# adaLN modulation on VectorE, summed over partitions by matmuls, with a new weave of DeltaNet and FoX's projections

**Profiler page.** One profiled execution on the slowest core, in us unless ns is written; L12 is line 12 of the kernel. 1 busy time (PEld: TensorE's weight loads), 2 busy tenths in 40 slices (PEclk: granted clock), 3 DMA queues, 4 the chain that ended last, 5 costly groups with the idle time before them and its releaser, 6 DMA issues. The chain is left out here.

```text
span 2172.1 us, 23919 instructions
## 1 busy us (share of the span) xinstructions
PE 1742.9 (80%) x6788; PEld 1122.4 (52%) x6788; DVE 1431.1 (66%) x3407; ACT 558.1 (26%) x1222; POOL 1191.0 (55%) x1060
## 2 busy tenths in 40 slices
PE   7999999976878798787899868857777766777775
PEld 7888888864555475555666636522223322222222
DVE  0523322037788878888878787877677768677675
ACT  1522221021355427512333031121111111112111
POOL 2000000007656577566577667667777776777775
PEclk8999999988989899898999989989988997889988
DMA  8443234429989798788899999999999998999996
GB/s 295 130 139 119 79 117 136 146 87 355 399 280 330 281 407 316 250 299 275 294 409 394 408 326 404 379 344 366 368 358 365 382 366 333 371 368 371 360 380 242
DMA packets 178360, 653.16 MB, mean 301 GB/s; under 512 B 20096, under 2 KB 20304, under 8 KB 177504
## 3 DMA queue, kind: packets, MB, share of 16 engines
q0 software_dynamic: 148112, 541.77, 66.9%
q1 hardware_dynamic: 29952, 109.20, 14.5%
q10 hardware_dynamic: 208, 1.08, 0.1%
HBM read 649.84 MB, written 2.10 MB: 300 GB/s over the span
## 5 line engine op out<-in xcount | busy, mean ns | idle before, releaser
L1767 PE MATMUL PS<-pool_e,diag 128*128 128x512 f32 x1408 | 752.6, 677 | 324.9 <-DVE diag L1327 320.2
L589 POOL DMA_INDIRECT pool_e<-in_peer_u,idx x384 | 479.3, 1248 | 742.5 <-DVE idx L1306 473.2
L1767 PEld LDWEIGHTS PS<-pool_e,diag 128*128 128x128 f32 x1408 | 281.3, 212 | 710.2 <-issue 365.3
L589 POOL DMA_INDIRECT pool_e<-in_peer_v,idx x448 | 480.7, 1073 | 155.9 <-issue 125.6
L1350 DVE SCALAR_TENSOR_TENSOR pool_e<-pool_e,H 128x1024 f32<-128x1024 f32 x384 | 469.4, 1223 | 109.9 <-DMA pool_e<-in_peer_u,idx 97.9
L1481 PE MATMUL PS<-hT,ring 128*128 128x256 f32 x1792 | 407.1, 386 | 3.3 <-ACT hT L881 3.3
L1481 PEld LDWEIGHTS PS<-hT,ring 128*128 128x128 f32 x1792 | 348.3, 195 | 76.2 <-issue 29.7
L903 ACT ACTIVATE acts<-dots 128x1 f32<-128x1 f32 x256 | 51.4, 203 | 608.6 <-DVE pool_e L1350 299.6
L1327 DVE TENSOR_SCALAR diag<-ident,acts,wts 128x128 f32<-128x128 f32 x416 | 140.9, 345 | 3.7 <-ACT acts L909 3.6
L1350 DVE SCALAR_TENSOR_TENSOR gT<-gT,H 128x1024 f32<-128x1024 f32 x64 | 78.4, 1225 | 78.3 <-DMA gT<-in_peer_u,idx 77.1
L909 ACT ACT_TABLE_LOAD x59 | 75.7, 1283 | 184.5 <-DVE pool_e L1350 184.4
(11 more groups left out here) (323 smaller groups left out, 1907.0 us busy)
## 6 DMA issues: line engine op xcount, KB each, us to landing
ring<-in_w_tiles SPq DMA_DIRECT2D x200, 512.0 KB, 4.5
pool_e<-in_peer_v,idx POOLq DMA_INDIRECT x448, 6.3
pool_e<-in_peer_u,idx POOLq DMA_INDIRECT x384, 6.5
hT<-in_x_cols SPq DMA_DIRECT2D x2, 1024.0 KB, 8.3
mods<-in_ada_rows POOLq DMA_DIRECT2D x1, 2048.0 KB, 11.5
out_x<-X SPq DMA_DIRECT2D x4, 512.0 KB, 6.5
scores<-in_gain_rows POOLq DMA_DIRECT2D x1, 1536.0 KB, 15.9
X<-in_x_rows POOLq DMA_DIRECT2D x1, 1024.0 KB, 19.1
```

The source lines that it names most:

```text
L589: pool.indirect_dma_start(out=slot, out_offset=None, in_=table, in_offset=bass.IndirectOffsetOnAxis(ap=idx_sb[p][:, k:k + 1], axis=0),).th ...
L1767: ins = pe.matmul(PS[:, BANK_Y + half, :], diag[:, tile, :], rows[:, half * S:(half + 1) * S], start=False, stop=False, skip_group_check=True)
```

**Timings so far.**

- time, median of 3 runs: 2175.07 us (2172.28 to 2176.78)
- profiled execution, span: 2172.1 us
- TensorE matmul busy: 1742.9 us (80%)
- VectorE busy: 1431.1 us (66%)
- ScalarE busy: 558.1 us (26%)
- GpSimd busy: 1191.0 us (55%)

**Reference program.**

```python
mod = jax.nn.silu(c) @ w_ada[l] + b_ada[l]            # (1, 1024) @ (1024, 6144)
sh1, sc1, gt1, sh2, sc2, gt2 = [m[:, None, :] for m in jnp.split(mod, 6, axis=-1)]
h = rms_norm(x, g_pre_mix[l]) * (1.0 + sc1) + sh1
proj = h @ w_in[l]
...
ya = forgetting_attention(fq, fk, fv, log_f) @ fox_w_o[l]
...
qkv = causal_short_conv(jnp.concatenate([gq, gk, gv], axis=-1), conv_w[l])
...
ob = rms_norm(gated_delta_rule(q_b, k_b, v_b, g_dec, beta), gdn_norm_w[l]) * jax.nn.silu(gz)
yb = ob @ gdn_w_o[l]
...
mix = (gate_a * ya + gate_b * yb) @ w_out[l]
x = x + gt1 * rms_norm(mix, g_post_mix[l])
h2 = rms_norm(x, g_pre_ffn[l]) * (1.0 + sc2) + sh2
y2 = peer(h2, peer_w_query[l], peer_keys1[l], peer_keys2[l], peer_u[l], peer_v[l])
x = x + gt2 * rms_norm(y2, g_post_ffn[l])
```

**Modification.** The modulation leaves TensorE's 128-column matmuls. VectorE now takes the 12 blocks of four weight tiles in slices of 128x512 (one k of four tiles), multiplies each by silu(c) of that k as a scalar of each partition and adds them into two running sums; two matmuls with a matrix of ones then add the two sums over the partitions into the bank where the block's result stood before. The row blocks' weights leave the ring and are loaded into H2, at fixed places of the weight stream, and their slices stand, two at a time, behind stages of the first half's convolutions, projections and mixing. The column blocks alternate between the ring and H2. The sum of squares of x moves ahead of the first column block. FoX's projections no longer stand before attention and DeltaNet: 14 of the DeltaNet stages are woven with them, and the others with attention. The broadcast loads of the modulation rows, gains and x rows wait until the column blocks are done. The loops over the weight stream are written out.

```diff
@@ -67,7 +67,23 @@
 N_W = W_Q + N_Q
-USES = list(range(N_W)) + list(range(W_CONV, W_ROW)) + list(range(W_MIX, N_W))
+PASS = list(range(W_CONV, W_ROW)) + list(range(W_MIX, N_W))
+USES = PASS + PASS
+N_ADA_COL = N_COL // 4
+N_ADA = N_ADA_COL + N_ROW // 4
+ROW_LOADS = {4: 4, 9: 5, 15: 6, 20: 7, 26: 8, 31: 9, 36: 10, 42: 11}
+ROW_PIECES = {
+    ("conv", 1): 4, ("conv", 2): 4, ("conv", 3): 4, ("conv", 4): 4,
+    ("conv", 7): 5, ("conv", 8): 5, ("conv", 9): 5, ("conv", 10): 5,
+    ("gz", 1): 6, ("gz", 2): 6, ("gz", 3): 6, ("fq", 0): 6,
+    ("fq", 2): 7, ("fq", 3): 7, ("fk", 0): 7, ("fk", 1): 7,
+    ("fv", 0): 8, ("fv", 1): 8, ("fv", 2): 8, ("fv", 3): 8,
+    ("ga", 0): 9, ("gb", 0): 9, ("yab", 0): 9, ("ga", 1): 9,
+    ("ga", 2): 10, ("gb", 2): 10, ("yab", 2): 10, ("ga", 3): 10,
+    ("ga", 4): 11, ("gb", 4): 11, ("yab", 4): 11, ("ga", 5): 11,
+}
@@ -96,13 +112,16 @@
 def first_stages(u):
-    out = [(("norm", u), 3.4), (("small", u), 3.4)]
+    out = [(("norm", u), 3.4), (("normed", u), 0.0), (("small", u), 3.4)]
     convs = [(("conv", u, c), 3.4) for c in range(N_CONV)]
     out += [(("unit", u, j), 0.9) for j in range(4)]
-    out += [((w, u, c), 3.4) for w in ("fq", "fk", "fv") for c in range(4)]
-    return out + [(("cols", u), 0.2)]
+    return out
+def fox_stages(u):
+    return [((w, u, c), 3.4) for w in ("fq", "fk", "fv") for c in range(4)]
@@ -119,11 +138,6 @@
-def mod_stages():
-    return [(("row", c), 6.8) for c in range(N_ROW // 4)]
 def added_by_pe(n):
@@ -152,19 +166,40 @@
     order = []
+    gone_pieces = [0] * N_ADA
+    def pieces(b, n):
+        for _ in range(n):
+            order.append(("piece", b, gone_pieces[b]))
+            gone_pieces[b] += 1
             order.extend([("pe",) + stage, ("post",) + stage])
-    now([(("ada_col", c), 0) for c in range(N_COL // 4)])
-    now(first_stages(0))
-    now(woven(woven(attention_stages(0), deltanet_stages(0)), mod_stages()))
+            b = ROW_PIECES.get((stage[0],) + stage[2:])
+            if b is not None:
+                pieces(b, 2)
+                if gone_pieces[b] == KD:
+                    order.extend([("pe", "row", b - N_ADA_COL), ("post", "row", b - N_ADA_COL)])
+    pieces(0, KD)
+    order.append(("pe", "norm", 0))
+    pieces(1, KD)
+    order.extend([("pe", "ada_col", 0), ("post", "ada_col", 0)])
+    pieces(2, KD)
+    order.extend([("post", "norm", 0), ("pe", "ada_col", 1), ("post", "ada_col", 1)])
+    pieces(3, KD)
+    order.extend([("pe", "ada_col", 2), ("post", "ada_col", 2), ("pe", "ada_col", 3), ("post", "ada_col", 3)])
+    now(first_stages(0)[1:] + [(("cols", 0), 0.2)])
+    deltanet = deltanet_stages(0)
+    now(woven(deltanet[:14], fox_stages(0)))
+    now(woven(deltanet[14:], attention_stages(0)))
     last = last_stages(0)
-    front = (last[cut:] + first_stages(1) + attention_stages(1)
+    front = (last[cut:] + first_stages(1) + fox_stages(1) + [(("cols", 1), 0.2)] + attention_stages(1)
              + [(stage, max(cost, 2.2)) for stage, cost in deltanet_stages(1)] + last_stages(1))
...
@@ -339,10 +374,11 @@
-        silu_cb = Vr[:, HT:NT, :].rearrange("p a (k m) -> p (a k) m", m=P)
         grow = scores0[:, 0:12, :].rearrange("p (a b) k -> p a (b k)", a=3)
+        ada_in = (ring_t, H2)
+        ada_sum = ((scores0[:, 12:14, :].rearrange("p a b -> p (a b)"), scores0[:, 14:16, :].rearrange("p a b -> p (a b)")),
+                   (diag[:, :, :].rearrange("p a b -> p (a b)"), work[:, :, :].rearrange("p a b -> p (a b)")))
         vec_sum = (H2[:, NT - 1, :], scores0[:, 0:4, :].rearrange("p a b -> p (a b)"))
...
@@ -464,6 +501,9 @@
+        def ada_job(b):
+            return ("ada_col", b) if b < N_ADA_COL else ("row", b - N_ADA_COL)
         def wait_v_used(eng, n):
@@ -491,31 +531,41 @@
             sp.dma_start(silu_c[:, :], c_cols).then_inc(c_landed, 16)
-            for s in range(RING):
-                sp.dma_start(ring_t[:, s, :], w_tiles[s]).then_inc(w_landed[s], 16)
+            def ada_tiles(b):
+                col = b < N_ADA_COL
+                base = W_COL + 4 * b if col else W_ROW + 4 * (b - N_ADA_COL)
+                for s in range(4):
+                    if col and b % 2 == 0:
+                        sp.dma_start(ring_t[:, s, :], w_tiles[base + s]).then_inc(w_landed[s], 16)
+                    else:
+                        sp.dma_start(H2[:, s, :], w_tiles[base + s]).then_inc(ada_landed[s], 16)
+            def weight(use):
+                s = use % RING
+                sp.dma_start(ring_t[:, s, :], w_tiles[USES[use]]).then_inc(w_landed[s], 16)
+            ada_tiles(0)
             sp.dma_start(hT[:, :, :], x_cols[0]).then_inc(xc_landed, 16)
-            sp.dma_start(keys[:, :, :], keys_t).then_inc(keys_landed, 16)
-            def tile(r, s, back):
-                sp.wait_ge(w_used, r * RING + (s + 1 - RING))
-                sp.dma_start(ring_t[:, s, :],
-                             w_tiles[bass.ds(r * RING + (s - back), 1)].rearrange("o p m -> (o p) m")
-                             ).then_inc(w_landed[s], 16)
-            with sp.Fori(1, N_W // RING) as r:
-                for s in range(RING):
-                    tile(r, s, 0)
-            wait_full(sp, ("qy", 0, N_Q // 2 - 1))
-            sp.dma_start(hT[:, :, :], x_cols[1]).then_inc(xc_landed, 16)
-            again = N_W + (W_ROW - W_CONV)
-            with sp.Fori(N_W // RING, again // RING) as r:
-                for s in range(RING):
-                    tile(r, s, N_W - W_CONV)
-            with sp.Fori(again // RING, len(USES) // RING) as r:
-                for s in range(RING):
-                    tile(r, s, again - W_MIX)
+            ada_tiles(1)
+            sp.wait_ge(ada_done, KD)
+            ada_tiles(2)
+            sp.wait_ge(ada_done, 2 * KD)
+            ada_tiles(3)
+            sp.wait_ge(ada_done, 3 * KD)
+            for use in range(len(USES)):
+                if use < len(PASS) and use in ROW_LOADS:
+                    sp.wait_ge(ada_done, ROW_LOADS[use] * KD)
+                    ada_tiles(ROW_LOADS[use])
+                if use == RING:
+                    sp.dma_start(keys[:, :, :], keys_t).then_inc(keys_landed, 16)
+                if use == len(PASS):
+                    wait_full(sp, ("qy", 0, N_Q // 2 - 1))
+                    sp.dma_start(hT[:, :, :], x_cols[1]).then_inc(xc_landed, 16)
+                if use >= RING:
+                    sp.wait_ge(w_used, use + 1 - RING)
+                weight(use)
             for i in range(NT):
@@ -579,6 +629,7 @@
+            pool.wait_ge(mod_cols, 2)
             pool.dma_start(mods[:, :, :].rearrange("p a b -> p (a b)"),
@@ -660,11 +711,7 @@
             act.activation(silu_c[:, :], silu_c[:, :], ACT.Silu).then_inc(silu_ready, 1)
-            act.wait_ge(silu_ready, 1)
             act.wait_ge(base_ready, 1)
-            for k in range(KD):
-                ins = act.mul(silu_cb[:, k, :], ones[:, :], silu_c[:, k:k + 1])
-            ins.then_inc(silub_ready, 1)
@@ -677,6 +724,7 @@
+            def normed(u):
                 act.wait_ge(mod_cols, 2)
...
@@ -997,11 +1045,35 @@
+            def piece(b, k):
+                n = b * KD + k
+                src = ada_in[0 if b < N_ADA_COL and b % 2 == 0 else 1][:, 0:4, k * P:(k + 1) * P]
+                if k == 0:
+                    for s in range(4):
+                        if b < N_ADA_COL and b % 2 == 0:
+                            dve.wait_ge(w_landed[s], 16 * (b // 2 + 1))
+                        else:
+                            dve.wait_ge(ada_landed[s], 16 * (b // 2 + 1 if b < N_ADA_COL else b - 1))
+                    if b == 0:
+                        dve.wait_ge(silu_ready, 1)
+                    if b >= 2:
+                        wait_full(dve, ada_job(b - 2))
+                to = ada_sum[b % 2][k % 2].rearrange("p (j m) -> p j m", j=4)
+                if k < 2:
+                    ins = dve.tensor_scalar(to, src, silu_c[:, k:k + 1], None, ALU.mult)
+                else:
+                    dve.wait_ge(ada_done, n - 1)
+                    ins = dve.scalar_tensor_tensor(out=to, in0=src, scalar=silu_c[:, k:k + 1], in1=to,
+                                                   op0=ALU.mult, op1=ALU.add)
+                ins.then_inc(ada_done, 1)
             def ada_col(c):
                 for j in range(4):
-                    ins = dve.scalar_tensor_tensor(out=diag[:, j, :], in0=bank(("ada_col", c))[:, j * P:(j + 1) * P],
+                    ins = dve.scalar_tensor_tensor(out=pool_e[:, c, j * P:(j + 1) * P], in0=bank(("ada_col", c))[:, j * P:(j + 1) * P],
                                                    scalar=1.0, in1=ident[:, :], op0=ALU.mult, op1=ALU.mult,
...
@@ -1422,9 +1495,9 @@
                 use = n_w[0]
-                assert USES[use] == n and (use >= N_W) == (u == 1)
+                assert USES[use] == n and (use >= len(PASS)) == (u == 1)
                 n_w[0] += 1
-                pe.wait_ge(w_landed[use % RING], 16 * (use // RING + 1))
```

(28 more changed lines are left out.)

**Effect.** Run time went down by 0.73%.

| | time before | time after | ratio | 95% interval |
|---|---|---|---|---|
| first measurement | 2173.7 us | 2162.0 us | 0.9927 | 0.9900 to 0.9953 |
| once more, on another chip | 2180.5 us | 2153.1 us | 0.9881 | 0.9849 to 0.9914 |

The change makes the kernel faster, by 12 us and by 27 us. The forecast was 53 us. The ratios and intervals are those on record; the quotients of the two medians are 0.9946 and 0.9874. The two intervals overlap from 0.9900 to 0.9914, so a fall of some 19 to 22 us fits both measurements. The profiled execution of the kernel after has a span of 2160.5 us, that of the kernel before 2172.1 us.

What follows compares the result with a forecast made beforehand. The prediction took TensorE to bound the kernel until the experts start at about 480 us. Start 16 us plus rows 47 us minus 10 us given back made 53 us saved, 2122 us, with a range of 2108 to 2142 us.

Steps and rivals of the forecast that it cites:

- VectorE's slices fit into its idle time: Rows, before the experts: VectorE's 64 slices (44 us) fit into its idle time, and no bytes are added.
- the 10 us set for what is given back: Before the experts: 8 us for TensorE waits left without filler, 2 us for loads colliding with the first convolution weights.
- Start, forecast 16 us: Up to the small projection: it starts near 40 us instead of about 56 us, 28 us of it for loads.
- the other three terms: Start, after the loads: last block's eight slices 5.5 us, two matmuls 2 us, diagonal sums and first normalised column about 4 us.
- Rows, forecast 47 us: Row blocks: 63.6 us of row matmuls go, sixteen 512-column matmuls of 16.4 us come instead, 47 us saved.
- its worst case: Slices delay evictions 1.4 us at some 40 stages, TensorE gets the lower clock: 65 us or more back, 2187 us; slower 0.03.
- The 2 us for loads that collide with the first convolution weights: Given back: broadcast loads and row weights now collide with the first convolution weights, 2 us.
- What TensorE saves brings the experts forward: Until the experts start at about 480 us: TensorE bounds the kernel, so its savings bring the whole expert stage forward.
- The new weave: DeltaNet and attention: projections cover DeltaNet's first stages, the rest has no filler for TensorE's waits; 8 us given back.

**Why the prediction was right in direction and wrong in size.**

The forecast was 2122 us, 53 us less than before; measured were 12 us less and, on another chip, 27 us less. The first expert gather, which both kernels must reach before their second and longer stage, came at 465.9 us instead of 488.9 us, 23.0 us earlier. So 30 us of the forecast's 53 us were lost ahead of that gather. The stage behind it took 1683.2 us before. In the first profile of the changed kernel it took 1694.6 us and in the second 1684.9 us: the further 11 us of the first measurement did not come again, and what they were stays open.

**Main cause.** What failed is the step that VectorE's slices fit into its idle time, together with the 10 us set for what is given back: of what the start and the rows saved, 32 us were given back, 20.8 us of them because TensorE stood at sums whose slices VectorE had not reached. The modulation really did leave TensorE: its matmuls up to the first gather fell from 99.8 us to 31.9 us. Of these 67.9 us, 32.6 us came back as idle time (50.8 us before, 83.4 us after) and 12.2 us because all other matmuls, the same ones as before, took longer (338.3 us before, 350.5 us after) at a mean granted clock of 0.90 instead of 0.94. 67.9 - 32.6 - 12.2 is the 23 us. Of this added idle time 10.9 us lie in the shorter start, where the forecast had already counted that TensorE waits for VectorE and the loads. The largest part is 20.8 us during the convolutions, 16.9 us of it in one wait: TensorE's list has the sum of the first row block right behind the place of its last slices, and TensorE, which used to run several tiles ahead of VectorE, stood there until VectorE had come through small steps, two fills (5.2 us) that held ScalarE too, and a convolution. With the sums put four projections later and nothing else changed, 17.7 us of these 20.8 us vanished, a new wait of 5.1 us for weights came, and the gather came another 11.8 us earlier. With 25 us of VectorE's slice work left out instead, 16.6 us of the waits stayed. So the order makes them for the most part, and not the amount of work.

**Start, forecast 16 us.** The forecast was that the loads set the start: the last column block's slices were to begin when its weights had landed, at 28 us. They began at 33.13 us, with no wait for a load:

```profile
33.13 0.49 DVE L1064 TENSOR_SCALAR diag<-H,silu_c 128x512 f32<-128x512 f32 x1
...
38.04 2.07 PE L1524 MATMUL PS<-diag,ones 128*128 128x512 f32 x2 [6.77 <-DVE work L1068]
```

From 27.7 us VectorE was still at the reciprocal and the eight multiplications of the norm and at the second block's diagonal sums, which stand ahead of these slices in its list. So 5 us were lost to VectorE's order here too. The eight slices then took 4.9 us instead of 5.5 us: six of them took 746 ns each instead of the assumed 692 ns, but each started 0.66 us after the one before it. The two sums took 3.5 us instead of 2 us, in a stretch with a granted clock of 0.69 (33 to 44 us), and the rest 2.3 us instead of 4 us. The small projection was forecast near 40 us and started at 43.8 us; up to the first convolution 12.0 us were saved. So the loads were the wrong thing to price for the last block, and the errors of the other three terms partly cancelled.

**Rows, forecast 47 us.** The forecast took 63.6 us of matmuls against 16.4 us of sums. The sums took 20.4 us, so 43 us were saved. The forecast's price, some 2 us for a row block's two sums, came from matmuls of the same shape. Six row blocks took that (2.1 us each); the first two, whose sums followed the waits, took 4.0 and 3.9 us.

**VectorE's slices fit into its idle time.** This was the step that failed. By share of busy time it is true: VectorE is busy for 45 of 84 us in the convolutions. But a matmul that needs a slice's result ties TensorE to the moment at which VectorE gets there, and in this list the last slices stood behind small steps, fills and a convolution, which TensorE had not waited for before. The forecast did name VectorE's order as a danger, but for the evictions behind the slices (1.4 us at each of some 40 stages), and not for the sum that waits for the slices. Behind the convolutions, where six of the eight row blocks' slices stand, TensorE's idle time grew by only 1.0 us.

**Given back, forecast 10 us.** Of what the start and the rows saved, 32.2 us came back (12.0 + 43.2 - 23.0): 20.8 us in the convolutions' waits, and 11.7 us in longer matmuls from the unit norms to the output projection (busy time fell by 39.4 us there, although 63.6 us of row matmuls went and only 12.5 us of sums came). The idle time of that stretch, for which the forecast had 8 us, grew by only 1.0 us: 17.9 us before, 18.9 us after. The 2 us for loads that collide with the first convolution weights did not show: in the convolutions TensorE waited only for the two sums. The forecast spoke of the lower clock only in its worst case; it belonged in the likeliest one. The stretch's granted clock was 0.91 instead of 0.96.

**What TensorE saves brings the experts forward.** This step had a flaw which has nothing to do with VectorE. With three quarters of the row matmuls simply left out of the kernel before, TensorE had 41.6 us less to do, and the gather came only 13.5 us earlier: 14.0 us went into longer matmuls of the rest, and 14.1 us into idle time, as the waits for weights grew from 7.9 to 24.8 us. A busy TensorE was hiding the pace of the weight loads. The changed kernel does not show that second part, and has no wait for weights up to the gather; its row weights bypass the ring.

**The new weave** was not the loss for which the forecast had set 8 us aside. With the old weave put back and the modulation left on VectorE the gather came 12.0 us later, at 477.9 us, for the most part through another standstill of 11.1 us at a row block's sum, right after the unit norms.

**What to carry to other kernels.**

When work moves from the bottleneck engine to an idle one, ask where the bottleneck engine must wait for its result, and put that use several stages behind the work: the share of idle time says nothing about whether the other engine is there in time. Ask too what else waits for the moved work: here the release of the weight loads hung on the same slices. Time taken off a busy TensorE is not worth its full length either: price the remaining matmuls at the clock that a less busy stretch is granted, and look at which load or ring was hidden behind the removed work. A marker inside the kernel, such as the first gather, separates a shortened stage from the spread of a long stage behind it.

**What the runs showed of the hardware.**

The granted clock was lower in a stretch without any long wait. From 200 to 250 us the longest wait of TensorE in the kernel after was 1.2 us and it was busy for 46.9 of 50 us, yet the granted clock was 0.86. In the kernel before it was 0.93 over the same time, with row blocks of 7 to 9 us of dense matmuls between the short steps; its waits were no fewer and no shorter in sum (four, 3.1 us, in both kernels). The two stretches hold in part different steps. The two rows, before and after:

```profile
200.00:250.00 50.00, 47.53 (x350) 43.19 (x351) 13.40 (x36) 12.08 (x36) 0.00 (x0) 0.93 0.28 88
```

```profile
200.00:250.00 50.00, 46.89 (x308) 41.48 (x307) 19.91 (x46) 12.55 (x37) 0.00 (x0) 0.86 0.24 88
```

Both are means of the two levels, 1.2 and 2.4 GHz, so by an estimate from them 28% of the stretch was at the lower one instead of 14%. Moreover, the kernel with the sums later had 14.6 us less idle time and still a mean clock of 0.88 to its first gather (0.90 in the changed kernel): idle time that is removed does not by itself bring the clock back. Which property of the short steps lowers it was not tried.

The Trainium skill, in "TensorE: Matmul & The Clock Gate", section "A second HAM failure mode: psum-queue depth-cycling", tells of a kernel in which frequent short idle times between groups of matmuls made the clock go back and forth between its two levels. The trace agrees in so far as the granted clock was 0.86 in a stretch with three waits of 0.8 to 1.2 us and one of 0.3 us. That the waits are the reason is not shown: the kernel before had four waits of 3.1 us in sum there, and 0.93.
